# Moving late side loads of a two-block kernel: halo, norm weights and expert keys, with the last squares on VectorE

### What does this kernel compute?

```python
x = first_block(...)        # mixer, MLP, gated embedding: h = h + e * gate
h = concat([meta, x])       # the "halo" holds the meta rows that core 0 adds to its window
hn = rms_norm(h, norm_mix_g);  proj = hn @ w_in
h = h + y(proj) @ w_out     # short convolution and conformer convolution
hn = rms_norm(h, norm_ffn_g)
q = (hn @ w_q).reshape(t, 8, 256)                 # 8 heads
s1, s2 = q[..., :128] @ keys[:, 0].T, q[..., 128:] @ keys[:, 1].T   # 128 keys each
v1, i1 = top_k(s1, 16);  v2, i2 = top_k(s2, 16)
vals, pos = top_k(v1[..., :, None] + v2[..., None, :], 16)          # of 256 pairs
idx = e1 * 128 + e2;  gates = softmax(vals)       # 128 experts for each token
act = gelu(einsum("chkd,cd->chk", u[idx], hn))
h = h + einsum("chk,chkd->cd", act * gates, v[idx])
out = rms_norm(h, final_norm_g)
```

### Which lines change?

The halo and the last two norm weights are issued at pair `G_Q` with the other side inputs, and VectorE waits for them there. The keys come as two transfers of 512 KB, one behind the fourth pair of query tiles (`G_WQ + 6`) and one behind the last pair of the stream; each half of the scores waits for its own. Two keep-warm matmuls follow each of the last 12 `v` tiles. The squares of the last norm are made by VectorE, into an unused part of `hn`, in place of ScalarE.

```diff
             sp.dma_start(cols[:, :], cols_in).then_inc(S["cols_in"], 16)
+            def load_keys(half, done):
+                sp.dma_start(keys[:, half * KD:(half + 1) * KD, :].rearrange("p q n -> p (q n)"),
+                             keys_in[:, half * KD * N_KEYS:(half + 1) * KD * N_KEYS]).then_inc(done, 16)
+
             for g in range(0, G_END, 2):
...
                     for c in range(2):
                         sp.dma_start(rows[c * L:(c + 1) * L, :, :].rearrange("p a n -> p (a n)"),
                                      rows_in[c].partition_broadcast(L)).then_inc(S["side_in"], 16)
-                if g == G_GATE:
-                    sp.dma_start(halo[:, :], halo_in).then_inc(S["late_in"], 16)
-                    sp.dma_start(keys.rearrange("p q n -> p (q n)"), keys_in).then_inc(S["late_in"], 16)
+                    sp.dma_start(halo[:, :], halo_in).then_inc(S["side_in"], 16)
                     for q in range(4):
                         sp.dma_start(rows_q[q * OWN:(q + 1) * OWN, :, :].rearrange("p a n -> p (a n)"),
-                                     rows_q_in[q].partition_broadcast(OWN)).then_inc(S["late_in"], 16)
+                                     rows_q_in[q].partition_broadcast(OWN)).then_inc(S["side_in"], 16)
+                if g == G_WQ + KD - 2:
+                    load_keys(0, S["late_in"])
+            load_keys(1, S["ident_in"])
...
                 pe.wait_ge(S["qT_out"], half + 1)
+                if half:
+                    pe.wait_ge(S["ident_in"], 32)
+                else:
+                    pe.wait_ge(S["late_in"], 16)
                 for hd in range(HEADS_G):
...
-            pe.wait_ge(S["late_in"], 96)
             for k in range(KD):
                 query_tile(0, k)
...
                 own_tile(7, ring[:, gather_slot(g), :], wdiag[:, n, :], n == 0, n == GATHERS - 1).then_inc(S["v_used"], 1)
+                if n >= 20:
+                    keep_warm(2, 5)
             pair_mean(N_FINAL)
...
-            act.wait_ge(S["h_done"], 5)
-            row_squares(N_FINAL, hq[:, :])
             act.wait_ge(S["hn_done"], 3)
...
-            dve.wait_ge(S["side_in"], 48)
+            dve.wait_ge(S["side_in"], 128)
...
-            dve.wait_ge(S["late_in"], 96)
             dve.wait_ge(S["h_done"], 2)
             link(V.tensor_tensor(h[:, :], h[:, :], halo[:, :], ALU.add))
...
             dve.wait_ge(S["h_done"], 5)
+            V.scalar_tensor_tensor(hn[:, QUART:], hq[:, :], 1.0 / D, hq[:, :], ALU.mult, ALU.mult,
+                                   accum_out=ssq[:, N_FINAL:N_FINAL + 1]).then_inc(S["ssq_done"], 1)
             V.scalar_tensor_tensor(hn[:, 0:QUART], hq[:, :], inverse_rms(N_FINAL), rows_q[:, FINAL, :], ALU.mult, ALU.mult)\
                 .then_inc(S["hn_done"], 1)
```

### Where does the old version spend its time?

How to read it: one execution, slowest core, us unless ns; L and a number is a source line. 1 busy time by engine, 2 the same in 40 slices (tenths; PEclk the granted TensorE clock), 3 DMA queues, 4 the chain that set the end, 5 groups by cost and what they waited for, 6 DMA issues and landing times.

```text
span 428.4 us, 5242 instructions; the slowest of 8 cores (419.2 to 428.4 us)
## 1 busy us (share of the span) xinstructions
PE 340.5 (79%) x2126; PEld 148.2 (35%) x2128; DVE 149.3 (35%) x363; ACT 71.9 (17%) x135; POOL 90.9 (21%) x102
## 2 busy tenths in 40 slices
PE   6999998999999879999987767978617654555664
PEld 2768654556465423333322213633200000011111
DVE  0211386241383421201102227432898776400000
ACT  3102463114641100000010100313210000000000
POOL 1000005500100010000000000103275665656630
PEclk9799999999999996999998998988955555556555
DMA  7999999998525658999999999999299999999990
GB/s 208 314 333 307 270 319 340 329 340 324 200 98 159 234 184 268 307 318 341 337 322 350 341 333 339 338 336 317 71 255 324 325 331 319 310 293 319 316 307 30
DMA packets 22505, 122.17 MB, mean 285 GB/s; under 512 B 2640, under 2 KB 3152, under 8 KB 12112
## 3 DMA queue, kind: packets, MB, share of 16 engines
q1 hardware_dynamic: 12976, 88.07, 62.8%
q0 software_dynamic: 9216, 33.56, 24.8%
q10 hardware_dynamic: 288, 0.20, 0.1%
HBM read 121.56 MB, written 0.13 MB: 284 GB/s over the span
## 4 chain that ended last, share of the span: by engine, by line
PE 21%; DMA 18%; POOL 13%; issue 12%; DVE 3%; POOLq 1%; SPq 0%; ACT 0%; DVEq 0%
PE psum L368 16%; DMA ring<-in_stream 15%; POOL ring L1139 13%; DMA ring<-in_v,arena 2%; PE psum L384 1%; PE psum L363 1%; PE psum L375 0%; SPq L330 0%; PE psum L641 0%; PE psum L578 0%; POOLq L1139 0%; PE psum L665 0%; PE psum L664 0%; PE psum L392 0%; DVE arena L1501 0%
## 5 line engine op out<-in xcount | busy, mean ns | idle before, releaser
L375 PE MATMUL psum<-ring,arena 128*32 128x256 f32 x448 | 47.4, 527 | 27.6 <-DMA ring<-in_v,arena 22.0
L368 PE MATMUL psum<-ring,xT 128*64 128x512 f32 x256 | 63.6, 644 | 6.3 <-DMA ring<-in_stream 5.4
L839 PE MATMUL psum<-arena 128*128 128x512 bf16 x62 | 31.4, 609 | 28.3 <-DVE ring L1557 28.0
L1557 DVE SCALAR_TENSOR_TENSOR ring<-ring,psum 128x1024 f32<-128x1024 f32 x32 | 38.9, 1220 | 10.7 <-DMA ring<-in_u,arena 9.8
L1139 POOL DMA_INDIRECT ring<-in_u,arena x32 | 32.4, 1013 | 29.8 <-issue 27.0
L368 PE MATMUL psum<-ring,arena 128*64 128x512 f32 x160 | 37.3, 597 | 0.0
L1139 POOL DMA_INDIRECT ring<-in_v,arena x32 | 32.1, 1003 | 22.4 <-issue 22.1
L368 PEld LDWEIGHTS psum<-ring,xT 128*64 128x64 f32 x256 | 18.2, 146 | 44.9 <-issue 32.0
L375 PEld LDWEIGHTS psum<-ring,arena 128*32 128x32 f32 x448 | 12.0, 128 | 60.4 <-DMA ring<-in_v,arena 49.1
L445 PE MATMUL psum<-ring,arena 128*128 128x512 f32 x64 | 30.0, 604 | 0.0
L413 PE MATMUL psum<-arena,ring 128*128 128x256 f32 x128 | 29.8, 391 | 0.0
(11 more groups left out here) (318 smaller groups left out, 349.3 us busy)
## 6 DMA issues: line engine op xcount, KB each, us to landing
ring<-in_stream SPq DMA_DIRECT2D x79, 1024.0 KB, 29.1
consts<-in_consts SPq DMA_DIRECT2D x1, 1177.5 KB, 16.5
arena<-in_x SPq DMA_DIRECT2D x2, 512.0 KB, 5.3
arena<-in_keys SPq DMA_DIRECT2D x1, 1024.0 KB, 28.3
rows<-in_rows SPq DMA_DIRECT2D x2, 384.0 KB, 33.9
ring<-in_u,arena POOLq DMA_INDIRECT x32, 11.2
ring<-in_v,arena POOLq DMA_INDIRECT x32, 11.1
h<-in_x_last SPq DMA_DIRECT2D x1, 256.0 KB, 34.3
```

The costliest lines, as they stand in the source:

```text
L368: mm = mm_(bank[b][c * L:(c + 1) * L, :], lhsT, w[:, c * HALF:(c + 1) * HALF], start=first, stop=last)
L375: mm = mm_(bank[b][rs, 0:QUART], lhsT, w[:, q * QUART:(q + 1) * QUART], start=first, stop=last)
L839: mm = mm_(psum[n % 2][:, c * HALF:(c + 1) * HALF], part_sum[:, n % PAIRS, :], xparts[:, c * HALF:(c + 1) * HALF], start=True, stop=True)
L1557: V.scalar_tensor_tensor(row, row, 1.0, psum[n % 2][:, :], ALU.mult, ALU.mult, accum_out=dots[:, n:n + 1]).then_inc(S["dot_done"], 1)
```

### How long did it take before?

| what | value |
|---|---|
| time, median of 3 runs (lowest to highest) | 428.88 us (428.12 to 430.02) |
| the profiled execution: time, and span of its slowest core | 430.23 us, 428.4 us |
| spans of the 8 cores | 419.2 to 428.4 us |
| busy: TensorE, VectorE, ScalarE, GpSimd | 340.5, 149.3, 71.9, 90.9 us |
| moved by DMA | 122.17 MB, mean 285 GB/s |
| first gather issued by GpSimd | 307.31 us |
| mean of one 128x512 keep-warm matmul (line 363) | 454 ns |
| granted TensorE clock, 270 to 300 us and 395 to 428 us | 0.89, 0.50 |

### What did the forecast say?

The prediction took the kernel to be bound, where the change acts, by what its DMA engines move. It summed 428.9 - 4.0 (loads) - 0.6 (end) = 424.3 us, with a range of 421.2 to 427.0 us.

### Did it help?

The edit saved 1.2% of the run time.

The kernel with the change takes 423.73 us in the median (422.81 to 425.72, 5 runs), the kernel before 428.88 us (428.06 to 430.02). The ratio is 0.988, with an interval of 0.9846 to 0.9914: faster by 1.2%, or 5.15 us. The profiled execution took 423.13 us, its slowest core spanned 421.3 us, and the bytes moved are the same, 122.17 MB.

What follows compares the result with a forecast made beforehand.

Steps and rivals of the forecast that it cites:

- The DMA bounds this stretch: Before the last pair of the first eight query tiles: removing 1.57 MB at 338 GB/s lands that pair about 4.6 us earlier.
- Half of the keys, right behind the pair, are in time: At the first scores: half the keys takes 1.55 us, and the scores start 3.14 us after the pair's first matmul.
- The first gather and all 64 move with the first scores: Gather stage: first routing and first gather follow the scores, and the 64 gathers, keeping the DMA full, move with them.
- Some of the 4.65 us is lost between MLP and mixer: MLP-to-mixer part, TensorE itself nearly the limit: some of the 4.6 us is lost, leaving -4 us expected.
- The second half of the queries wins only about 3 us: Second query tiles: they win only about 3 us, and the second routing with them.
- there is slack for that behind the gathers' places: Second routing: its smaller win of about 3 us is covered by slack behind the gathers' buffers.
- At the end the added matmuls lift the clock and save 0.5 us: Last gathered tiles: one takes 1.08 us at the low clock; if added matmuls lift it, some 0.5 us is saved.
- the squares on VectorE up to 0.2 us: Last norm: squares on VectorE instead of ScalarE, 0.42 us, save at most 0.2 us.
- The strongest way to slower: Last twelve tiles: clock stays low, lag up to 0.5 us a tile adds 6 us, about 430.5 us; slower given 0.06.

### Why was the prediction right, and which terms were off?

The main cause of the measured -1.2% is that 1.57 MB of side loads no longer stand ahead of the last weight pair of the first eight query tiles. With the loads moved alone the kernel took 419.99 us against 424.85 us, a ratio of 0.9876 (0.9849 to 0.9903), which is the gain of the whole change (0.988); with the end changed alone the ratio was 0.9994 (0.9975 to 1.0013), which is none that could be measured.

- *The DMA bounds this stretch, and bytes taken out of it bring the last pair of the first query tiles earlier by their own time, 1.57 MB at 338 GB/s, 4.65 us.* Right, and shown in parts. In one session, against a run with the old loads, the pair started 1.70 us earlier without the halo and norm weights ahead of it (0.52 MB, 1.55 us at that rate), 3.41 us earlier without the keys (1.05 MB, 3.10 us), and 4.76 us earlier without either. The kernel before and the changed kernel differ by 5.12 us there, in the mean over the cores. Each of these starts is from one execution, and over the 23 runs of the kernel before the mean span of the cores scatters by 0.7 us (one standard deviation): the order and the rough proportion are shown, the tenths are not. What was queued ahead cost the pair about its own transfer time, and moved behind the pair it cost it nothing that these runs resolve. The Trainium skill says in "DMA: Bandwidth & Descriptors", section "Queues, rings and completion order", that each DMA engine takes the descriptors of a ring in order. The shifts that grow with the bytes agree with that.

- *Half of the keys, right behind the pair, are in time.* In time, but with less room than was counted. The scores start 3.49 us after the pair's first matmul in the mean, against 3.60 us before the change. The half of the keys was counted as 1.55 us behind the pair's start; it landed 2.61 us behind it in the mean, and on the slowest core the scores waited 0.15 us for it. What the additional microsecond is stays open.

- *The first gather and all 64 move with the first scores, since the gathers keep the DMA full.* Right in the main: the first gather's issue moved by 5.31 us and the last one's by 5.95 us; in the other session, with the loads alone moved against only the end changed, they moved by 4.10 and 3.73 us, again from single executions. The DMA's share between 312 and 360 us on the slowest core was 0.98 before and 1.00 after.

- *Some of the 4.65 us is lost between MLP and mixer, where TensorE itself is nearly the limit, so the loads bring 4.0 us.* This is the step that failed: the term was too small, if only by a little. The loads alone measured -5.3 us (-6.4 to -4.1, which leaves out 4.0 and includes 4.65), and no loss is to be seen at the pair, which moved by 4.76 us with the loads alone and 5.12 us in the change. The timeline of TensorE shows why. Before, on the slowest core, it waited for pair after pair of the stream from 248 us on:

```profile
241.12 5.46 PE L368 MATMUL psum<-ring,xT 128*64 128x512 f32 x24
...
248.35 1.94 PE L368 MATMUL psum<-ring,xT 128*64 128x512 f32 x8 [1.77 <-DMA ring<-in_stream]
...
251.68 1.94 PE L368 MATMUL psum<-ring,xT 128*64 128x512 f32 x8 [1.40 <-DMA ring<-in_stream]
...
258.45 5.35 PE L368 MATMUL psum<-ring,xT 128*64 128x512 f32 x16 [2.27 <-DMA ring<-in_stream]
...
267.13 1.95 PE L743 MATMUL psum<-ring,xT 128*64 128x256 f32 x16 [0.87 <-DMA ring<-in_stream]
```

  After, on the slowest core there, it starts the same products 0.4 us earlier, runs 40 matmuls without a wait, and meets the stream again only at 254.57 us:

```profile
240.74 8.80 PE L373 MATMUL psum<-ring,xT 128*64 128x512 f32 x40
249.48 0.66 PE L389 MATMUL psum<-consts,arena 128*128 128x128 f32 x4
250.06 3.65 PE L373 MATMUL psum<-ring,xT 128*64 128x512 f32 x16
254.57 1.94 PE L373 MATMUL psum<-ring,xT 128*64 128x512 f32 x8 [0.85 <-DMA ring<-in_stream]
257.50 1.95 PE L748 MATMUL psum<-ring,xT 128*64 128x256 f32 x16 [1.00 <-DMA ring<-in_stream]
...
260.42 1.95 PE L748 MATMUL psum<-ring,xT 128*64 128x256 f32 x16 [0.38 <-DMA ring<-in_stream]
```

  The idle time in brackets was enough to give up. Over all eight cores, the waits of TensorE for the stream between 220 and 270 us sum to 5.5 us a core before, more than the 4.65 us, and to 1.3 us after. In the changed kernel TensorE is limiting up to some 250 us, but the short waits behind it (0.85, 1.00, 0.38 us) show that the DMA is the bound again before the first query tiles, and so the shift is whole there.

- *The second half of the queries wins only about 3 us, and there is slack for that behind the gathers' places.* The first half is right, if a little high: the second scores moved by 2.37 us. The slack was mostly used up, and what kept the wait cheap was something else. The first dot product frees the first of the 12 places in the ring, and the 13th gather needs that place. From the start of that product to the issue of the 13th gather it took 5.04 us before (316.54 to 321.58) and 2.51 us after (314.32 to 316.83), but 2.13 us of this cannot go: on the slowest core of the change the product takes 1.22 us and the issue follows 0.91 us behind its end. Five of the eight cores of the change are at these 2.13 us, and so are six with the loads alone moved. There the 13th gather came 2.66 us earlier than with only the end changed, where the first came 4.10 us earlier. GpSimd now meets that wait with the 13th gather on the slowest core:

```profile
316.09 1.00 POOL L1147 DMA_INDIRECT ring<-in_u,arena  x1 [1.31 <-issue]
319.26 1.00 POOL L1147 DMA_INDIRECT ring<-in_u,arena  x1 [2.17 <-DVE ring L1564]
```

  The wait costs little because the 12 gathers issued before it keep the transfers going: in 4 us windows from 312 to 324 us the DMA's share is 0.95 to 1.02 on every core of the change. The longest such wait, 4.99 us on one core with the loads alone moved, came with a share of 0.88 in one window.

- *At the end the added matmuls lift the clock and save 0.5 us, the squares on VectorE up to 0.2 us, counted as 0.6 us.* The mechanism is there in the trace, the gain is not in the time. On the slowest core the last `v` tile took 0.64 us instead of 1.08 us, and the granted clock from 395 us on was 0.76 instead of 0.50; on two of the eight cores, though, that tile took 0.64 us before the change too. From the start of the last add to the start of the sum over partitions it takes 1.03 us with the squares on VectorE (416.00 to 417.03) where it took 1.11 us with ScalarE (422.75 to 423.86), and from that add to the end of the kernel 5.38 us instead of 5.59 us in the mean over the cores. With these two edits alone the time changed by -0.06%, between -1.1 and +0.6 us. So some 0.5 us may be in it, and it is not shown. The Trainium skill's "TensorE: Matmul & The Clock Gate", section "Part 1: The HAM clock gate (the "warmup" mystery)", says that the slow clock is the resting state and that activity releases it. The tiles that fall from 1.08 to 0.64 us once matmuls fill the waits agree with that.

- *The strongest way to slower: the clock stays low, and the last 12 tiles fall behind their gathers.* It did not come. (Its price, 6 us on top of 424.3 us, makes 430.3 us, where 430.5 us was written.) In the change the tiles are at 0.64 us on every core by the fifth of these twelve. What backlog there was on the way, such as tiles 1.98 us apart where the clock was still low, could hold up no gather: the 64th gather needs the place of the 20th tile, and the first added matmuls stand behind the 21st. By the last tile the backlog was gone on the slowest core: TensorE waited 0.62 us for the gather of the last but one.

The two misses go in opposite directions, 1.3 us too little for the loads and up to 0.6 us too much for the end, so that 424.3 us came closer to the measured 423.73 us than its terms deserve; that much of it is luck.

### What carries over to other kernels?

Where one queue feeds a kernel at its limit, as here, a side load costs the next consumer behind it in the stream about its bytes divided by the rate; find the consumer that starts the last long stretch (here the first scores), and queue whatever it does not need behind its last weights or into a stretch where the ring is full. Before a loss is booked for a stage in which the compute engine is nearly the limit, look whether the stage behind it waits for the transfers again: if it does, the loss is made up there. A further gain of the same kind is limited here: on five of the eight cores the 13th gather already goes out as early as the first dot product lets it, so earlier first gathers will only wait longer there, and once the 12 gathers in flight no longer cover that wait, the second scores have to come earlier too. No run tried that.

### What did the runs show of the hardware?

In the gather stage TensorE's clock changed within a few tiles with what the engine did between them. On the slowest core of the kernel before, with one tile of 1.08 us and then a wait, again and again, the granted clock stays at 0.50, the lower of its two levels (1.2 GHz), to the end. On two other cores of that execution, where the last tiles came about 1.25 us apart, the very last tile took 0.64 us with nothing added. With two matmuls on zeros behind each of the last 12 tiles, the tiles go to 0.64 us after one to four of them in the changed kernel, and with only the end changed one wait of 1.62 us near the end was followed by a tile at 1.08 us again. The step is less than two: 1.08 to 0.64 us, a factor of 1.69, for the eight matmuls of a tile.
